# A block inverse by full products of masked left results plus identity, in twelve slots, with the backward direction one step behind

**Profile.** The page is one execution under the profiler, slowest core; times in us unless marked ns, Lnnn a source line. Parts: engine busy times, 40 slices in busy tenths (PEclk is TensorE's granted clock), DMA queues, the critical chain, the costliest instruction groups (busy, mean ns, idle before and its releaser), DMA issues.

```text
span 4667.1 us, 70429 instructions
## 1 busy us (share of the span) xinstructions
PE 4477.3 (96%) x29800; PEld 3184.7 (68%) x29800; DVE 2738.2 (59%) x4988; ACT 1058.8 (23%) x2422; POOL 125.8 (3%) x125
## 2 busy tenths in 40 slices
PE   8999999999989999999999999989999999989998
PEld 4555555555457666768886888546886888546887
DVE  3164545536257777645565666665666666674657
ACT  1053000012046666631002110341001010251000
POOL 0001000001000000000000000200000000120000
PEclk9999999999999999999999999989999999989999
DMA  5310222211100000121222222212222122211221
GB/s 209 146 62 37 91 108 108 108 55 69 71 1 3 3 3 3 39 82 72 90 76 79 84 91 82 74 53 72 91 86 86 73 91 82 90 37 72 91 91 45
DMA packets 27048, 339.10 MB, mean 73 GB/s; under 512 B 3024, under 2 KB 3024, under 8 KB 6896
## 3 DMA queue, kind: packets, MB, share of 16 engines
q1 hardware_dynamic: 24048, 324.51, 18.4%
q0 software_dynamic: 2688, 10.09, 0.6%
HBM read 330.40 MB, written 4.19 MB: 72 GB/s over the span
## 4 chain that ended last, share of the span: by engine, by line
PE 87%; DVE 7%; ACT 3%; issue 2%; DMA 1%; SPq 0%; ACTq 0%; DVEq 0%
PE ps L1526 46%; PE ps L1143 20%; PE ps L1152 2%; PE ps L1744 1%; PE ps L1675 1%; PE ps L1716 1%; PE ps L1727 1%; PE ps L1297 1%; PE ps L1196 1%; PE ps L1459 1%; PE ps L1804 1%; ACT arena L2109 1%; DVE arena L3476 1%; DMA arena<-in_panels 1%; PE ps L1605 1%
## 5 line engine op out<-in xcount | busy, mean ns | idle before, releaser
L1526 PE MATMUL ps<-arena 128*128 128x256 f32 (+1 forms) x9096 | 2109.5, 394 | 15.6 <-DVE arena L3139 15.6
L1526 PEld LDWEIGHTS ps<-arena 128*128 128x128 f32 x9096 | 1730.2, 191 | 382.0 <-DVE arena L3139 18.0
L1143 PE MATMUL ps<-arena 128*128 128x512 f32 (+3 forms) x2816 | 997.9, 515 | 0.4 <-DVE arena L2720 0.4
L1143 PEld LDWEIGHTS ps<-arena 128*128 128x128 f32 x2816 | 524.2, 190 | 460.1 <-issue 396.7
L3130 DVE TENSOR_TENSOR arena<-ps,arena 128x512 f32<-128x512 f32 (+1 forms) x250 | 157.5, 630 | 306.3 <-PE ps L1526 304.5
L3130 DVE TENSOR_TENSOR square<-ps,square 128x512 f32<-128x512 f32 (+1 forms) x145 | 99.1, 683 | 176.4 <-PE ps L1526 176.3
L3071 DVE TENSOR_TENSOR arena<-arena 128x1024 f32<-128x1024 f32 (+2 forms) x153 | 190.4, 1245 | 3.3
L2280 ACT COPY square<-ps 128x512 f32<-128x512 f32 (+1 forms) x65 | 37.2, 572 | 656.1 <-PE ps L1526 583.5
L2280 ACT COPY arena<-ps 128x384 f32<-128x384 f32 (+1 forms) x35 | 18.5, 529 | 572.4 <-PE ps L1526 546.5
L3484 DVE COPY_PREDICATED arena<-const,ps 128x256 f32<-128x256 int32 x192 | 83.8, 444 | 75.1 <-PE ps L1744 69.6
L3139 DVE TENSOR_TENSOR arena<-arena 128x1024 f32<-128x1024 f32 (+1 forms) x60 | 72.4, 1207 | 87.8 <-ACT square L2280 79.1
(11 more groups left out here) (382 smaller groups left out, 5058.5 us busy)
## 6 DMA issues: line engine op xcount, KB each, us to landing
arena<-in_panels SPq DMA_DIRECT2D x144, 2048.0 KB, 7.8
arena<-in_panels SPq DMA_DIRECT2D x9, 1536.0 KB, 6.4
arena<-in_bias POOLq DMA_DIRECT2D x8, 512.0 KB, 4.6
arena<-in_x_in SPq DMA_DIRECT2D x1, 3072.0 KB, 11.0
x_save<-arena POOLq DMA_DIRECT2D x1, 2048.0 KB, 7.5
arena<-x_save POOLq DMA_DIRECT2D x1, 2048.0 KB, 13.6
out_x<-arena SPq DMA_DIRECT2D x8, 256.0 KB, 2.9
arena<-in_panels SPq DMA_DIRECT2D x1, 1792.0 KB, 11.7
```

The lines of the kernel that those rows point to most:

```text
L1143: ins = pe.matmul(dest, left(k), right(k), start=(k == 0), stop=(k == nk - 1))
L1526: ins = pe.matmul(bank[:, j * cut.side:(j + 1) * cut.side], left[:, k, j * P:(j + 1) * P], right[k], start=(k == 0), stop=(k == cut.rows - 1))
```

**Starting point.**

| | us |
|---|---|
| median of 3 runs | 4671.94 (4669.48 to 4676.81) |
| span of the profiled execution | 4667.1 |
| TensorE busy in the span | 4477.3 (96%) |
| VectorE busy | 2738.2 (59%) |
| ScalarE busy | 1058.8 (23%) |
| GpSimd busy | 125.8 (3%) |
| first and last start of a right product (L1744) | 1350.8 and 2008.7 |

**Reference program.**

```python
def wkv_scan(s0, decay, k, v, kk, a, r, reverse):
    ...
    def step(S, inp):
        w_t, k_t, v_t, kk_t, kka_t = inp[:5]
        S = (S * w_t[:, :, None, :]
             - jnp.einsum('bhij,bhj->bhi', S, kk_t)[..., None] * kka_t[:, :, None, :]
             + v_t[..., None] * k_t[:, :, None, :])
        y = jnp.einsum('bhij,bhj->bhi', S, inp[5]) if emit else None
        return S, y

    S, ys = lax.scan(step, s0, xs, reverse=reverse)
    ...

def odd_mixer(...):
    ...
    for d, reverse in enumerate((False, True)):
        s_ctx, y_c = wkv_scan(s0, decay_c, k_dc, v_c, kk_c, a_c, r_c, reverse)
        _, y_d = wkv_scan(s_ctx, decay, k_d, v, kk, a, r, reverse)
        ys.append(y_d)
    y = rwkv_readout(ys[0] + ys[1], r, ...)
```

**Change tried.** Both the inverse and its transpose are kept, and each level computes both anew. The left result goes from PSUM through a masked copy by VectorE onto a tile that holds the identity (`step_sb`); then two sets of products with that tile give the next inverse and the next transposed inverse, and one copy by ScalarE takes both out of PSUM (`both_sb`). The transposes between the levels are gone. GpSimd writes the identity into the step tiles again, two levels ahead. A matrix lies on one or the other half of the partitions by level (`home`). The last level stays a half-size product. A group takes 12 slots where it took 16, the features and the readout are spread over these 12, and the backward `prep` stands one step behind the forward one.

```diff
+        lx_sb = [area(F0 + 5 * TOK + d * TILE // 2, 2, SIZE // 2, C // 2) for d in range(2)]
+        both_sb = [[tiles256[:, xt_at[par][d] // TILE:x_at[d] // TILE + 1:(x_at[d] - xt_at[par][d]) // TILE, :].rearrange(
+            "p w (a x) -> p a w x", a=2) for d in range(2)] for par in range(2)]
+        step_sb = [[step_tile(square[:, 1, 0:TILE]), step_tile(square[:, 1, TILE:2 * TILE])],
+                   [step_tile(square[:, 1, 2 * TILE:3 * TILE]), area(X1 + 2 * TILE, 2, SIZE // 2, C)]]
...
+        def home(level, h, pos):
+            return h if pos == 0 else h ^ level % 2
+        def turned_block_of(tile, level, q, h, pos):
+            at = (q, pos) if level == 0 else (turned_at(level, h, pos), q)
+            return tile[(half(home(level, h, pos)), *at)]
+        def inverse_blocks():
+            for q in range(SIZE // 2):
+                for pos in range(2):
+                    for h in range(2):
+                        yield q, pos, h
...
-        PREP_STEPS = 1 + 3 * LEVEL_STEPS
-        SCAN_AT = (0, 2, 3, 4, 6, 7, 8, 10, 11, 12, 14, 15)
+        FULL_STEPS = LEVEL_STEPS - 1
+        PREP_STEPS = 2 + 2 * LEVEL_STEPS
+        SCAN_AT = tuple(range(PREP_STEPS))
...
                 for k in range(PREP_STEPS):
-                    if t < groups:
-                        e["prep"](t, 0, k)
+                    behind = t * PREP_STEPS + k - 1
+                    if 0 <= behind < groups * PREP_STEPS:
+                        e["prep"](behind // PREP_STEPS, 1, behind % PREP_STEPS)
                     if t > 0 and k in SCAN_AT:
...
                     if t < groups:
-                        e["prep"](t, 1, k)
+                        e["prep"](t, 0, k)
...  GpSimd
+            def step_unit(d, level):
+                unit = ccol("ident2", 0, C).unsqueeze(1).unsqueeze(1).broadcast_to([P, 2, SIZE // 2, C])
+                pool.tensor_copy(step_sb[d][level % 2], unit).then_inc(sem("step_unit"), one("step_unit"))
+            def prep(t, d, k):
...
+                level, part = divmod(k - 2, 2)
+                if part == 1 and 0 <= level < FULL_STEPS and FULL_STEPS * t + level + 2 < FULL_STEPS * GROUPS * PAIRS:
+                    pool.wait_ge(sem(f"z{d}"), LEVEL_STEPS * t + level + 1)
+                    step_unit(d, level)
...  TensorE
-                    elif part == 1:
+                    elif level < FULL_STEPS:
                         pe.wait_ge(sem(f"lx_ready{d}"), LEVEL_STEPS * t + level + 1)
-                        right_product(t, d, level)
+                        next_inverse(t, d, level)
                     else:
-                        pe.wait_ge(sem(f"z_ready{d}"), LEVELS * t + level + 2)
-                        turn_inverse(t, d, ps[:, 2 * d + 1, 2 * P:4 * P])
+                        pe.wait_ge(sem(f"lx_ready{d}"), LEVEL_STEPS * (t + 1))
+                        last_product(t, d)
...
+            def next_inverse(t, d, level):
+                step = step_sb[d][level % 2]
+                for q, pos, h in inverse_blocks():
+                    a = home(level, h, pos)
+                    pe.matmul(ps[half(pos), 2 * d + a, (4 + q) * C:(5 + q) * C], turned_block_of(xt[t % 2][d], level, q, h, pos),
+                              step[half(a), pos, q, :], start=True, stop=True)
+                for q, pos, h in inverse_blocks():
+                    a = home(level, h, pos)
+                    ins = pe.matmul(ps[half(home(level + 1, h, pos)), 2 * d + a, (2 + q) * C:(3 + q) * C], step[half(a), pos, q, :],
+                                    turned_block_of(xt[t % 2][d], level, q, h, pos), start=True, stop=True)
+                ins.then_inc(sem(f"z{d}"), one(f"z{d}"))
...  ScalarE
-                        act.wait_ge(sem(f"lx{d}"), LEVEL_STEPS * t + level + 1)
-                        if level < LEVEL_STEPS - 1:
-                            ins = act.copy(lx_sb[d].rearrange("p a b c -> p a (b c)"), both_banks(d)[:, :, 0:P])
+                    elif part == 1 and level < FULL_STEPS:
+                        act.wait_ge(sem(f"z{d}"), LEVEL_STEPS * t + level + 1)
+                        act.copy(both_sb[par][d], both_banks(d)[:, :, P:3 * P].rearrange("p a (w x) -> p a w x", w=2)).then_inc(
+                            sem(f"x_ready{d}"), one(f"x_ready{d}"))
...
-                    else:
-                        x_copy(d, ps[:, 2 * d + 1, 2 * P:4 * P])
...  VectorE
-                elif k > 2 and (k - 2) % 3 == 1:
-                    level = (k - 2) // 3
-                    dve.wait_ge(sem(f"z{d}"), LEVEL_STEPS * t + level + 1)
-                    if level < LEVEL_STEPS - 1:
-                        ins = dve.copy_predicated(z, level_mask(d, level + 1), chunked(ps[:, 2 * d, 2 * P:4 * P]))
+                elif 2 <= k < 2 + 2 * FULL_STEPS and k % 2 == 0:
+                    level = (k - 2) // 2
+                    dve.wait_ge(sem("step_unit"), 2 * (FULL_STEPS * t + level) + d + 1)
+                    dve.wait_ge(sem(f"lx{d}"), LEVEL_STEPS * t + level + 1)
+                    dve.copy_predicated(step_sb[d][level % 2], level_mask(d, level + 1),
+                                        both_banks(d)[:, :, 0:P].rearrange("p a (b c) -> p a b c", b=SIZE // 2)).then_inc(
+                                            sem(f"lx_ready{d}"), one(f"lx_ready{d}"))
```

More of the change, by code:

```diff
@@ L655, in build_program @@
         SET = 2 * SIZE * (2 * P + 2 * C)
+        TILE = SIZE * C
+        xt_at = [[SETS0 + par * SET + 4 * SIZE * P + d * TILE for d in range(2)] for par in range(2)]
         bkn, uv, xt, bv = [], [], [], []
@@ L660, in build_program @@
             uv.append([area(o + (2 + d) * SIZE * P, SIZE // 2, 2, P) for d in range(2)])
-            xt.append([area(o + 4 * SIZE * P + d * SIZE * C, SIZE // 2, 2, C) for d in range(2)])
+            xt.append([area(xt_at[par][d], 2, SIZE // 2, C) for d in range(2)])
             bv.append(area(o + 4 * SIZE * P + 2 * SIZE * C, 2, 2, SIZE // 2, C))
@@ L665, in build_program @@
         X1 = CG0 + 12 * SIZE * C
-        x_sb = [area(o, SIZE // 2, 2, C) for o in (F0 + 5 * TOK, X1)]
-        lx_sb = [area(X1 + (1 + d) * SIZE * C, 2, SIZE // 2, C) for d in range(2)]
+        x_at = [X1, X1 + TILE]
+        x_sb = [area(o, 2, SIZE // 2, C) for o in x_at]
+        lx_sb = [area(F0 + 5 * TOK + d * TILE // 2, 2, SIZE // 2, C // 2) for d in range(2)]
+        tiles256 = arena.rearrange("p (m y) -> p m y", y=TILE)
+        both_sb = [[tiles256[:, xt_at[par][d] // TILE:x_at[d] // TILE + 1:(x_at[d] - xt_at[par][d]) // TILE, :].rearrange(
+            "p w (a x) -> p a w x", a=2) for d in range(2)] for par in range(2)]
+        step_tile = lambda flat_view: flat_view.rearrange("p (a b c) -> p a b c", a=2, b=SIZE // 2)
+        step_sb = [[step_tile(square[:, 1, 0:TILE]), step_tile(square[:, 1, TILE:2 * TILE])],
+                   [step_tile(square[:, 1, 2 * TILE:3 * TILE]), area(X1 + 2 * TILE, 2, SIZE // 2, C)]]
+        assert TOK == 3 * TILE and all((x_at[d] - xt_at[par][d]) % TILE == 0 == xt_at[par][d] % TILE for par in range(2) for d in range(2))
         out_panel = [area(W0 + UNIT, KD, COLS), area(F0, KD - 1, COLS)]
@@ L702, in shifted, with unit_mask, turned_at, plain_at @@
             return slice(at + part.start, at + part.stop)
+        def unit_mask(d):
+            m = ccol("level_t" if d == 0 else "level", 0, C).bitcast(I32)
+            return m.unsqueeze(1).broadcast_to([P, SIZE, C])
         def level_mask(d, level):
-            m = ccol("level_t" if d == 0 else "level", C * level, C).bitcast(I32)
-            return m.unsqueeze(1).broadcast_to([P, SIZE, C])
+            m = ccol("level" if d == 0 else "level_t", C * level, C).bitcast(I32)
+            return m.unsqueeze(1).unsqueeze(1).broadcast_to([P, 2, SIZE // 2, C])
+        def home(level, h, pos):
+            return h if pos == 0 else h ^ level % 2
+        def turned_at(level, h, pos):
+            return home(level - 1, h, pos)
+        def plain_at(level, h, pos):
+            return h if level == 0 else home(level - 1, h, pos)
+        def turned_block_of(tile, level, q, h, pos):
[6 more added lines that the diff above has]
+                        yield q, pos, h
         def both_banks(d):
@@ L726, in build_program @@
         LEVEL_STEPS = LEVELS - 1
-        PREP_STEPS = 1 + 3 * LEVEL_STEPS
-        SCAN_AT = (0, 2, 3, 4, 6, 7, 8, 10, 11, 12, 14, 15)
+        FULL_STEPS = LEVEL_STEPS - 1
+        PREP_STEPS = 2 + 2 * LEVEL_STEPS
+        SCAN_AT = tuple(range(PREP_STEPS))
         RECIPS = 6
         FEATURES = (
[L731 to L739, removed]
+            {0: [("recip", 0, 0)], 1: [("recip", 0, 1)], 2: [("recip", 0, 2)], 3: [("recip", 0, 3), ("lora", 0, 0)],
+             4: [("recip", 0, 4)], 5: [("lora", 1, 0), ("recip", 0, 5)], 6: [("kk", 0, 0)], 7: [("run", 0, 0)],
+             8: [("run", 0, 1)], 9: [("lora", 0, 1), ("run", 0, 2)], 10: [("lora", 1, 1), ("run", 1, 0)]},
+            {0: [("run", 1, 1)], 1: [("rate_k", 0, 0), ("run", 1, 2)], 2: [("key", 0, 0)],
```

(116 more changed lines are left out.)

19 lines of the change are left out of this document (10 added, 9 removed).

**Effect.** The kernel now needs 0.52% more time.

The changed kernel took 4692.85 us (median of 4 runs, 4692.57 to 4696.69) where the kernel before took 4670.71 us beside it; the ratio is 1.0052, with a 95% interval of 1.0037 to 1.0066. By the ratio it is some 24 us slower (the medians differ by 22), and the forecast was 4604 us. The loop took 658 us from its first to its last right product (1350.8 to 2008.7); its left products now reach from 1348.3 to 2031.3 us, 683 us.

A forecast was written before the change was run, and what follows sets the result against it. The prediction took TensorE to set the pace in the inversion loop, with VectorE limiting each pair's third group. Gains of 8 x (3.25 + 3.25 + 2) = 68 us gave 4604 us, range 4555 to 4648.

The forecast's parts named there:

- TensorE's work: Inversion loop: TensorE loses 0.37 us a level, eight times a group, 3.0 us, as cheaper products replace transposes and right product.
- The waits: Inversion loop: one hand-over less a level, so remaining waits shrink a little; twelve fuller slots keep the scan's chain covered.
- VectorE's limit: Third group of a pair: VectorE, busy 23.1 of 26.25 us, loses no work, so the gain is only 2 us.
- the way named for a slower end: GpSimd's refills stall VectorE through shared memory access: 4.8 us a group, 115 in all, 4719 us; slower end's chance 0.07.
- the 68 us: Whole inversion loop: forecast gain, eight pairs of groups gaining 3.25, 3.25 and 2 us.

**Why the prediction was wrong.**

The forecast was 4604 us, 68 us faster; the kernel became about 24 us slower by the ratio of the runs (4692.85 against 4670.71 us). The main cause is the one step by which the backward direction stands behind the forward one: with that alone undone the changed kernel took 4648.95 us, 44 us less, and with that alone done to the kernel before, it took 4711.30 us against 4666.02, 45 us more.

- **TensorE's work: about right in a group, not in sum.** The forecast took 3.0 us off a group (0.37 us a level as it wrote, 0.38 by its own terms), since two sets of products on all four array quarters replace a right product and two transposes. In the third group of a pair TensorE's busy time fell from 26.62 to 24.00 us, with the granted clock at 1.00 in both. Over the whole loop, where 24 groups would make 73 us, its busy time fell by 38 us (606.74 to 568.51), with the clock at 0.93 on average; how much of the shortfall is the clock is not shown.
- **The waits: the step that failed.** The forecast said that the waits that remain should shrink a little with TensorE's work, since a level has a hand-over less and the twelve slots cover the scan. It gave the step behind no term at all. From 1400 to 2000 us TensorE's idle time rose from 44.9 to 102.9 us, and 52.8 us of that is one wait, of the left product for ScalarE's copy. The scan itself stayed nearly covered: TensorE's largest waits in it were 10.7 us in all before and 14.3 us after. The loop issues the elementwise work on the features of the next pair, and on the readout of an earlier one, at the end of a slot. With the step behind, forward step k closes a slot and backward step k opens the next, so a 1 us feature stands between the two directions' copies in the queue of VectorE, or 4 us of table loads and activations in ScalarE's; the backward product waits for them. All 31 of the waits in the 52.8 us have such work between the two copies, and so have all 39 waits for the masked copy in the kernel before with the step behind; that the second copy merely follows the first made TensorE wait in none of them. In the same step both copies come first, and a whole slot passes before that engine's next copies are due. That the foreign work, and nothing else in the step, makes the 44 us is read from this order; no run moves that work alone with the step behind kept, but for the one exponential below. The Trainium skill ("PSUM — Partial Sum Buffer", Engine vs sequencer instructions) calls the queues of these engines strictly first in, first out; the trace agrees, as the second masked copy starts 1.38 us after the first (1893.09 and 1894.47), behind a feature of 1.01 us.
- **The pile of table loads.** Square root and exponential now share a slot in the second group of a pair, with the exponential first, so that 33 loads of 1.28 us stand in the loop where 27 stood, and the worst wait is 4.11 us. With the exponential one slot later the kernel took 4671.97 us, 21 us less. With that and both directions in the same step it took 4646.02 us, no more than 3 us better than with the same step alone, which is within the spread of the runs. The two gains do not add because in the same step ScalarE copies the inverse only in every second slot: the exponential, one slot later, still stands with the square root ahead of the same copy, 4 us in all, and the wait is 2.8 us with and without the move. So the pile still costs there, and no run takes it out of the way.
- **The clock.** The forecast took it as constant, and before the change it was 1.00 from 1400 to 2000 us. After the change it was 0.93, falling to 0.50 behind the 4.11 us hole. With 150 products that nobody reads put into idle holes it rose to 0.97, and the time fell by 8 us, so the clock is a part of the loss but not its main cause.
- **VectorE's limit: not settled.** The forecast gave the third group only 2 us of gain because VectorE is busy for most of it. It gained nothing (27.91 and 27.86 us, VectorE busy 24.24 and 24.22 of them), and 0.5 us with the directions in the same step. That fits a limit by VectorE, but no run lightens its work, so this is argued and not shown.
- **GpSimd, the way named for a slower end: wrong.** The forecast feared that GpSimd's refills of the identity would stall VectorE through shared memory access. A masked copy takes 443 ns where it took 444, and VectorE's busy time in the whole span is 2738.5 us after 2738.2. VectorE waited for a refill to end 20 times, 16.0 us in all, but the products behind the 19 of these copies that lie between 1400 and 2000 us did not wait for them. In the same step there is no such wait. A refill took 0.44 us on average, where the forecast estimated 0.6.
- **What is left of the 68 us.** With the step undone the kernel is about 20 us faster than the one before (4648.95 against 4667.57 us). The first group of a pair gained 3.2 us (28.57 to 25.34), as forecast; the third 0.5 where 2 were forecast; the second lost 2.3 (29.18 to 31.49) with the granted clock at 0.88 and the pile ahead of its copy, and this is where most of the rest went. The timetable matters as much: the new products in the old timetable of sixteen slots, with the directions in the same step, took 4707.83 us, 59 us more than in twelve. There every one of TensorE's 26 waits for a masked copy is behind feature or readout work in VectorE's queue, 31.7 us in all from 1400 to 2000 us; what makes up the rest of the 59 us was not settled.

**What to carry to other kernels.**

Where several chains share in-order queues, look at what stands in each queue between the copies that one stage needs: moving one chain by a single step can put foreign work there. Here that cost 44 us, where the rest of the change brought about 20. A part of a change that moves no work and looks like mere order needs a term in the sum. Cut work on the busiest engine only with an eye to what then fills it, since here the idle time also lowered its clock.

**What the runs showed of the hardware.**

A hole of 4.11 us in which TensorE waited without a product was followed by a granted clock of 0.50, the lower of its two levels (1.2 against 2.4 GHz), from 1838 to 1840 us, and of 0.75 on average in the 2 us after that. A load of ScalarE's function table took 1.28 us and started 0.01 us after the copy ahead of it ended (1833.35 and 1833.36); the activation followed at once (1834.65). The Trainium skill ("ScalarE: Activation LUTs", What ACT_TABLE_LOAD costs) gives 1283 ns, which agrees, and another 1380 ns or so to drain at each switch, which this trace does not show: the measured switch is 1.28 us.

With GpSimd refilling tiles beside it, VectorE's masked copy took 443 ns, as it did without (444). The refills of 256 columns took 0.40 us each in the middle (median) and 0.44 on average with the step behind, and 0.41 and 0.60 with both directions in the same step, the longest 1.21 us. What lengthened the long ones is not shown.
